# Reordering the opening of a fused decoder-layer kernel, and moving the bf16 copies of its scans from GpSimd to VectorE

## The edit

It does five things. (1) `k6` uses the rows `gC`, `gD` as scratch and not `h2`. With that `h0` 0 to 5 wait for less, and the loads of x tiles 0 and 1 of block 1 into `gC`, `gD` come after `k6`, at the end of the opening. (2) In the opening `ub` 4, 5 and `lg` 1 stand ahead of `k5` 1, `h0` 0, 1 ahead of `ub` 6, 7, `h0` 2, 3 ahead of `k6` 0, `lg` 3 ahead of the first GELUs, `h0` 4, 5 behind `zt` 0, and `le` 3 ahead of the last GELUs. (3) The GLU comes right after `zt` 1, the gate-a products (`pa0`) stand ahead of the gate-b products, and the last step (`mg0`) now multiplies gate b and adds. (4) The last x tiles and `ua`, `bi` of block 1 move a few slots earlier. (5) From block 1 on VectorE and not POOL copies the scans to bf16.

```diff
-                    ("lt", 0), ("lt", 1), ("lg", 0), ("k4", 0), ("k5", 0), ("sxm", 0), ("le", 0), ("lc", 2), ("lc", 3), ("ri", 2), ("ri", 3), ("k5", 1), ("sxa", 0), ("sxb", 0), ("ub", 4), ("ub", 5),
-                    ("lg", 1), ("lt", 2), ("lt", 3), ("sxc", 0), ("sxd", 0), ("lc", 4), ("lc", 5), ("sxm", 1), ("g0", 0), ("g0", 1), ("sxa", 1), ("sxb", 1), ("le", 1), ("g0", 2), ("g0", 3), ("ri", 4),
-                    ("ri", 5), ("sxc", 1), ("sxd", 1), ("ub", 6), ("ub", 7), ("lg", 2), ("lt", 4), ("lt", 5), ("lc", 6), ("lc", 7), ("g0", 4), ("g0", 5), ("k6", 0), ("sym", 0), ("le", 2), ("g0", 6),
-                    ("ri", 6), ("ri", 7), ("sya", 0), ("sya", 1), ("h0", 0), ("h0", 1), ("syb", 0), ("syb", 1), ("zt", 0), ("k6", 1), ("sym", 1), ("lg", 3), ("lt", 6), ("lt", 7), ("sya", 2), ("sya", 3),
-                    ("syb", 2), ("syb", 3), ("g0", 7), ("h0", 2), ("zt", 1), ("h0", 3), ("h0", 4), ("le", 3), ("h0", 5), ("h0", 6), ("h0", 7)):
+                    ("lt", 0), ("lt", 1), ("lg", 0), ("k4", 0), ("k5", 0), ("sxm", 0), ("le", 0), ("lc", 2), ("lc", 3), ("ri", 2), ("ri", 3), ("ub", 4), ("ub", 5), ("lg", 1), ("k5", 1), ("sxa", 0),
+                    ("sxb", 0), ("lt", 2), ("lt", 3), ("sxc", 0), ("sxd", 0), ("lc", 4), ("lc", 5), ("sxm", 1), ("g0", 0), ("g0", 1), ("sxa", 1), ("sxb", 1), ("le", 1), ("g0", 2), ("g0", 3), ("ri", 4),
+                    ("ri", 5), ("h0", 0), ("h0", 1), ("ub", 6), ("ub", 7), ("lg", 2), ("sxc", 1), ("sxd", 1), ("lt", 4), ("lt", 5), ("lc", 6), ("lc", 7), ("g0", 4), ("g0", 5), ("h0", 2), ("h0", 3),
+                    ("k6", 0), ("sym", 0), ("le", 2), ("g0", 6), ("ri", 6), ("ri", 7), ("lg", 3), ("sya", 0), ("sya", 1), ("syb", 0), ("syb", 1), ("zt", 0), ("h0", 4), ("h0", 5), ("k6", 1), ("sym", 1),
+                    ("lt", 6), ("lt", 7), ("le", 3), ("sya", 2), ("sya", 3), ("syb", 2), ("syb", 3), ("g0", 7), ("zt", 1)):
         add(kind, 0, i)
-        if (kind, i) == ("g0", 0):
-            add("xl", 1, 0)
-            add("xl", 1, 1)
-    for kind, b, i in (("xl", 1, 2), ("xl", 1, 3), ("pb0", 0, 0), ("pb0", 0, 1), ("xq", 1, 0), ("pb0", 0, 2), ("xq", 1, 1), ("xs", 1, 0), ("pb0", 0, 3), ("pb0", 0, 4), ("xs", 1, 1), ("pb0", 0, 5),
-                       ("xt", 1, 0), ("pb0", 0, 6), ("pb0", 0, 7), ("glm", 0, 0), ("gle", 0, 0), ("gle", 0, 1), ("xt", 1, 1), ("glm", 0, 1), ("gle", 0, 2), ("gle", 0, 3)):
+    for kind, b, i in (("xl", 1, 0), ("xl", 1, 1), ("glm", 0, 0), ("gle", 0, 0), ("gle", 0, 1), ("glm", 0, 1), ("gle", 0, 2), ("gle", 0, 3), ("h0", 0, 6), ("h0", 0, 7), ("xq", 1, 0), ("xq", 1, 1), ("xl", 1, 2), ("xl", 1, 3),
+                       ("pa0", 0, 0), ("pa0", 0, 1), ("pa0", 0, 2), ("xs", 1, 0), ("pa0", 0, 3), ("pa0", 0, 4), ("xs", 1, 1), ("pa0", 0, 5), ("xt", 1, 0), ("pa0", 0, 6), ("pa0", 0, 7), ("xt", 1, 1)):
...
-            plan(n, (("M6", (("xq", 2),)), ("W0", (("xs", 2), ("xq", 3))), ("W1", (("xt", 2), ("xs", 3))),
-                     ("W2", (("xt", 3),)), ("W3", (("ua", 0),)), ("F2", (("ua", 1), ("bi", 0), ("ua", 2), ("ub", 0))), ("F3", (("ua", 3), ("bi", 1), ("ub", 1), ("lc", 0))), ("F4", (("lc", 1), ("ub", 2), ("ri", 0))),
+            plan(n, (("M2", (("xq", 2), ("xq", 3))), ("M4", (("xs", 2),)), ("M5", (("xt", 2),)), ("M6", (("xs", 3),)), ("W0", (("xt", 3),)),
+                     ("W2", (("ua", 0),)), ("W3", (("ua", 1), ("bi", 0))), ("F2", (("ua", 2), ("ub", 0))), ("F3", (("ua", 3), ("bi", 1), ("ub", 1), ("lc", 0))), ("F4", (("lc", 1), ("ub", 2), ("ri", 0))),
...
                 elif kind == "xl":
-                    if b == 1 and i >= 2:
+                    if b == 1 and i < 2:
+                        e.wait_ge(set_v, SET_V["out"])
+                    elif b == 1:
                         e.wait_ge(gout_a, 4)
+                        e.wait_ge(xq_a, 4 + i - 1)
...
-                elif kind == "le":
-                    v0 = 8 * (4 * b + i)
-                    if i == 0 and b > 0:
-                        e.wait_ge(*fill_of(("pb", b - 1, 7)))
+                elif kind == "le" and b == 0:
+                    v0 = 8 * i
...
-                    if i == 2:
-                        e.wait_ge(set_v, SET_V["out"])
+                    if i in (0, 6):
+                        e.wait_ge(set_v, SET_V["out" if i else "E"])
...
-                    p3, p4 = h2_f[:, 0:1024], h2_f[:, 1024:2048]
+                    p3, p4 = gC[:], gD[:]
...
                         e.tensor_copy(out=carry_lru[:, m:m + 1], in_=lru_buf(b, m, 2)[:, TB - 1:TB]).then_inc(lru_v, 1)
+                    if b > 0 and i == 0:
+                        e.wait_ge(*fill_of(("pb", b - 1, 7)))
+                    if b > 0:
+                        for m in tiles:
+                            e.tensor_copy(out=blk(A3, m), in_=lru_buf(b, m, 2)).then_inc(a3_done, 1)
...
-                    t = gate0(i)
-                    e.wait_ge(*drain_of(("ga", b, i)))
-                    e.wait_ge(*fill_of(("pa", b, i)))
-                    e.scalar_tensor_tensor(out=t, in0=t, scalar=1.0, in1=bank_of(("pa", b, i)), op0=ALU.add, op1=ALU.mult).then_inc(drained_by(("pa", b, i)), 1)
+                    e.wait_ge(*drain_of(("pa", b, i)))
                     e.wait_ge(*drain_of(("pb", b, i)))
-                    e.wait_ge(*drain_of(("pa", b, i)))
                     if i > 0:
                         e.wait_ge(mrg_v, i)
-                    e.tensor_tensor(out=blk(hid, i), in0=t, in1=gate1(i), op=ALU.add).then_inc(mrg_v, 1)
+                    e.tensor_tensor(out=blk(hid, i), in0=t, in1=gate0(i), op=ALU.add).then_inc(mrg_v, 1)
```

42 lines of the change are left out of this document (23 added, 19 removed).

## The program it belongs to

```python
h = rms_norm(x, g_mix); z = h @ w_in + b_in          # u_a 512, u_b 1024, gate_a 1024, gate_b 1024 columns
y_a = s5_mixer(u_a, ...)                             # complex diagonal state space model, GELU, GLU
y_b = rglru_mixer(u_b, ...)                          # conv of width 4, gates r and i, h = a*h + b*x scan
merged = gate_a * (y_a @ w_a_out) + gate_b * (y_b @ w_b_out)
x = x + merged @ w_o
x = x + (silu(h2 @ w_ffn_gate) * (h2 @ w_ffn_up)) @ w_ffn_down      # h2 = rms_norm(x, g_ffn)
gate_p = sigmoid(rms_norm(x, g_ple_gate) @ w_ple_gate + b_ple_gate)
x = x + gate_p * rms_norm(p @ w_ple, g_ple)
return rms_norm(x, g_final)
```

## Baseline

| | |
|---|---|
| median of 3 executions | 1226.46 us (1225.63 to 1227.74) |
| profiled execution | 1230.47 us |
| its span on the slowest core | 1228.8 us (cores: 1211.2 to 1228.8) |
| TensorE matmul busy | 1021.5 us, 83% |
| VectorE busy | 646.5 us, 53% |
| ScalarE busy | 509.7 us, 41% |
| GpSimd busy | 172.9 us, 14% |
| mean granted TensorE clock, core 6 | 0.932 of full speed |

### Its profile

How to read it: one execution, slowest core, us unless ns; L and a number is a source line. 1 busy time by engine, 2 the same in 40 slices (tenths; PEclk the granted TensorE clock), 3 DMA queues, 4 the chain that set the end, 5 groups by cost and what they waited for, 6 DMA issues and landing times.

```text
span 1228.8 us, 18327 instructions; the slowest of 8 cores (1211.2 to 1228.8 us)
## 1 busy us (share of the span) xinstructions
PE 1021.5 (83%) x5824; PEld 481.4 (39%) x5824; DVE 646.5 (53%) x959; ACT 509.7 (41%) x735; POOL 172.9 (14%) x301
## 2 busy tenths in 40 slices
...
GB/s 217 205 199 93 146 170 202 198 151 231 172 83 140 217 186 138 206 194 152 218 204 154 206 113 152 308 97 206 139 103 120 146 189 257 133 177 151 106 95 69
DMA packets 85421, 204.07 MB, mean 166 GB/s; under 512 B 33168, under 2 KB 36304, under 8 KB 85328
## 3 DMA queue, kind: packets, MB, share of 16 engines
...
## 4 chain that ended last, share of the span: by engine, by line
PE 55%; DVE 13%; issue 11%; ACT 9%; DMA 6%; SPq 3%; POOL 2%; DVEq 0%; ACTq 0%; POOLq 0%
PE ps L804 28%; PE ps L979 5%; PE ps L952 5%; PE ps L1009 4%; DMA u_rows<-w 3%; PE ps L964 3%; PE ps L989 3%; DVE lcx L1353 2%; SPq L667 2%; PE ps L811 2%; DMA slot<-w_bf 1%; PE ps L999 1%; ACT hm L1020 1%; POOL A L766 1%; ACT L1111 1%
## 5 line engine op out<-in xcount | busy, mean ns | idle before, releaser
L804 PE MATMUL ps<-h,slot 128*128 128x512 bf16 x1216 | 279.1, 389 | 18.8 <-ACT ftmp L1020 17.9
L804 PE MATMUL ps<-hm,slot 128*128 128x512 bf16 x896 | 224.9, 403 | 22.3 <-DMA slot<-w_bf 9.5
L804 PEld LDWEIGHTS ps<-h,slot 128*128 128x128 bf16 x1216 | 119.8, 100 | 170.5 <-issue 37.4
L1484 DVE TENSOR_TENSOR hid<-ftmp,ps 128x512 bf16<-128x512 f32 x88 | 59.2, 684 | 190.9 <-ACT ftmp L1020 130.2
L804 PEld LDWEIGHTS ps<-hm,slot 128*128 128x128 bf16 x896 | 89.3, 102 | 141.0 <-issue 52.6
L1020 ACT ACTIVATE ftmp<-ps 128x512 f32<-128x512 f32 x88 | 51.3, 597 | 92.3 <-PE ps L804 58.6
L979 PE MATMUL ps<-slot,hid 128*128 128x512 bf16 x384 | 87.5, 384 | 2.1 <-DVE hid L1484 2.1
L1020 ACT ACTIVATE hid<-ps,hcol 128x512 f32<-128x512 f32 x58 | 39.2, 685 | 114.9 <-PE ps L804 114.9
L1353 DVE SCALAR_TENSOR_TENSOR lcx<-a2r,colp_sb,lcx 128x512 f32<-128x512 bf16 (+1 forms) x96 | 74.2, 773 | 10.3
L720 POOL TENSOR_SCALAR rcol<-stat 128x1 f32<-128x1 f32 x80 | 20.8, 260 | 399.5 <-ACT hid L1144 148.7
L715 POOL DMA_DIRECT2D slot<-wall x64 | 35.8, 562 | 273.1 <-PE ps L804 203.4
...
## 6 DMA issues: line engine op xcount, KB each, us to landing
slot<-w_bf SPq DMA_DIRECT2D x185, 512.0 KB, 5.4
slot<-wall POOLq DMA_DIRECT2D x63, 512.0 KB, 12.0
w_bf<-slot SPq DMA_DIRECT2D x52, 512.0 KB, 10.4
x_res<-x SPq DMA_DIRECT2D x16, 512.0 KB, 9.8
out<-x_res SPq DMA_DIRECT2D x16, 512.0 KB, 3.4
w_bf<-wall POOLq DMA_DIRECT2D x11, 512.0 KB, 17.9
stmp<-x SPq DMA_DIRECT2D x10, 512.0 KB, 7.0
gB<-gains SPq DMA_DIRECT2D x8, 512.0 KB, 7.3
```

Of the source, the lines that this page charges most:

```text
L804: mm = e.matmul(bank, lhsT=w[:, c0 + k * step:c0 + k * step + 128], rhs=rhs(k), start=(k == 0), stop=(k == kt - 1))
L1484: e.tensor_tensor(out=blk(hid, i), in0=F(i % 2), in1=bank_of(("fu", b, i)), op=ALU.mult).then_inc(drained_by(("fu", b, i)), 1)
```

## Forecast, written ahead of the run

VectorE's queue was taken to bound the opening up to `k6`, TensorE from 174.09 to about 204 us, then VectorE the merge. Terms -8.3 - 7.6 + 1.6 + 1.0 = -13.3 us gave 1213.2 us, range 1205 to 1223.

## Measured

Run time went down by 1.5%.

| | before | changed |
|---|---|---|
| median | 1226.05 us (4 executions) | 1209.21 us (4) |
| ratio | | 0.9849, 95% interval 0.9819 to 0.9878 |
| profiled execution | 1230.47 us | 1204.75 us |
| span of its slowest core | 1228.8 us (core 6) | 1203.1 us (core 7) |
| VectorE / GpSimd busy | 646.5 / 172.9 us | 655.0 / 147.7 us |

The change made the kernel faster by 1.5%, 16.8 us by the medians; forecast were 13.3 us and 1213.2.

What follows compares the result with a forecast made beforehand.

Steps and rivals of the forecast that it cites:

- (a): Opening, `ub` 4, 5 and `lg` 1 ahead of `k5` 1: VectorE's 5.02 us wait goes, 4.4 us won there.
- (e): Opening's tail, GLU and merges up to `wo`: TensorE sets the rate, `wo` 0 starts at 208.8, 8.3 us won.
- (g): Scan copies on VectorE: 0.42 us each, 1.6 us lost in block 0's feed-forward, 1.0 later; bounds 0 and 7.7.
- (h): Block 0's feed-forward, `ri` stall: copy no longer behind POOL's weight load, earlier `bi` doing the same; 7.6 us won.
- rival 5: Whole kernel: the feed-forward stall is replaced by another and the opening gives 2 us; about 1226 us, chance 0.06.
- (b): Opening, `h0` 0, 1 ahead of `ub` 6, 7: cold matmuls leave 1.5 us of the 4.4 won.
- (c): Opening, `k6` using `gC`, `gD` as scratch: same instructions and SBUF operands, 0 us.
- (d): Opening, `lg` 3 ahead of GELU, `zt` 0 and `h0` 4, 5 ahead of `sym` 1: this part alone loses 2.3 us.
- (f): End of opening, later loads of block 1's x tiles: taken as 0 us, at worst 7.5 late for tiles 2, 3.
- rival 6: Block 1's x loads in series make it slower, deciding from a 27 us landing time; 1236 us at 30, chance 0.08.

Runs made afterwards that it cites:

- e5: The changed kernel with `h0` 0, 1 put behind `ub` 6, 7 and `lg` 2: ratio 0.9942 to the kernel before.
- e6: The changed kernel with `k6` 1 and `sym` 1 ahead of `zt` 0 and `h0` 4, 5: ratio 0.9911 to the kernel before.
- e12: The changed kernel with `h0` 0, 1 behind `ub` 6, 7, `lg` 2 and `k6` 1, `sym` 1 ahead of `zt` 0, `h0` 4, 5: 1223.53 us.
- e13: The kernel of e12 unaltered, run again on another chip: 1219.21 us, ratio 0.9899 to the kernel before.
- e4: The changed opening and merge alone, with block 1's steps in their old slots and copies on POOL: 1214.69 us, ratio 0.9896 to the kernel before.
- e7: The changed kernel with block 1's `xq`, `xs`, `xt`, `ua`, `bi` back in their old slots: 1225.65 us, ratio 0.9985 to the kernel before.
- e9: The changed kernel with the split merge in its old order, gate-b products before gate-a: ratio 0.9938 to the kernel before.
- e1: The kernel before with only the scan copies from block 1 on moved to VectorE: 1224.44 us, ratio 0.9982.
- e8: The changed kernel with each VectorE copy made twice, the second waiting for the first: 1234.19 us, ratio 0.9871 to the kernel before.
- e11: The changed kernel unaltered, run once more on another chip: 1227.14 us, ratio 0.9879 to the kernel before.
- e3: The changed kernel with all copies back on GpSimd (POOL): 1217.41 us, ratio 0.9922 to the kernel before.
- e2: The kernel before with block 1's `bi` 0 and `ua` 1 one slot earlier, copies still on POOL: 1226.76 us, ratio 0.9993.

## Review

### Why the prediction was right or wrong

The time, 1209.2 for 1213.2, lay in the range, and the mechanisms of (a), (e), (g) and (h) are the ones that the runs show. Several sizes were off, and the part that `bi` was given in (h) was wrong. Two sums were slips: the terms of the bound in (g) add up to 7.5, not 7.7, and rival 5 to 1227.1, not 1226. Neither touches the forecast.

**(a)** Right. `sxa` 1 at 106.79 less 1.7, against about 106; the `ri` stall ended at 118.59 less 1.7 = 116.9, forecast 117.6.

**(b)** Right on its place: `lc` 6 at 127.19 less 1.7 = 125.5, forecast 126.5, behind the wait of 4 us; `k6` 0 at 132.5, forecast 133.7. That the wait costs what it lasts was too simply put: e5 removed it, and of the 3.9 us 2.7 were there at `zt` 1 and none in the mean span.

**(c)** Right, 0: from `k6` to `sym` 0 it took 8.45 us in both kernels (135.00 to 143.45, 134.22 to 142.67). `sym` 0 came 2.3 us earlier (mean of 8), forecast 1.3.

**(d)** Right: `zt` 1 was evicted at 177.4, less 1.7 = 175.7, forecast 176.3. The price of 2.3 us held at `zt` 1 only: with `sym` 1 first (e6) it came 2.6 us earlier (means of 8, 172.5 and 175.1), but `wo` 0 only 1.6 and the end not at all; with (b) undone too (e12, e13), the span was 5 us shorter. What the sum left out is that time won in the opening can be lost again in the pace of the matmuls behind it.

**(e)** The mechanism was right, the term mis-sized. `wo` 0 started at 212.6 against 218.6 (means of 8), 6.0 us won, not 8.3, with the wait of 3.06 as forecast (3.1). On core 7 it took 35.6 us from the eviction of `zt` 1 to `wo` 0, and not 32.5. The 3.1 more stand in the rows: the 16 matmuls of the GLU took 5.18 us, not the 3.5 priced at full clock, and TensorE waited 1.38 for an `xs`. On the other side, `wo` then kept its clock: 16 in 3.61 and 32 in 7.07 us (0.22 each), where 32 took 9.91 before: 2.8 us that the sum lacked. And 2.9 us of `xs` and `xt` were only moved from behind `wo` to ahead of it (e4, e7). The opening taken alone is worth 10.6 us (e4), and 7.1 us hang on pa ahead of pb (e9).

**(f)** Right. The tiles were issued at 158.94 and 159.37 us and landed in 13.5 and 19.5 us; tiles 2 and 3 in 7.6. No engine waited for tiles 0 and 1. ScalarE waited 1.84 us for tile 3 at its square sum (198.14), up to 0.84 on four other cores, and VectorE for none at `xs`. The landing time stayed well under the 27 us from which rival 6 decides.

**(g)** The price of the copy was right to the digit, 0.42 us, and the row of 256 and that of 1024 columns had it between them. The trace agrees with the rule of the Trainium skill, "VectorE: DVE Perf Modes", The perf-mode tier table, that a float32 copy in SBUF goes at two elements a cycle. What the copies cost in VectorE's queue was mis-sized in its distribution: at `sym` 0 0.1 us more wait (9.99 against 9.89), not 0.8, but probably more than 1.0 later: e1 gave back 4.7 us of 6.5 after block 0, in part by more waits for loads, and e8 paid 3 there for 24 more casts. The bound of 7.7 held: 24 more casts cost 6.0.

The rule of the Trainium skill on the shared port, "SBUF — State Buffer", Who interferes with whom, would have shown as casting loads held back. TensorE waited 0.0 us for `slot<-wall` from 230 to 400 us, where these loads stand beside block 1's copies, in the changed kernel and with twice the copies in e8. The loads issued from 270 to 320 us landed in 14.8 us in e8 and in 13.7 in e11, those from 320 to 400 in 8.9 and 10.4 (medians). No run here shows a loss by that rule.

**(h)** The stall went as forecast, and its cause was the one named (e3). Its size depends on what stands beside it: as a mean over cores 8.5 us in the kernel before and 7.1 in e4, with block 1's old slots, 11.8 in e2 and 12.0 in e3, with `bi` early. The copies are worth 2.4 us alone (e1), 1.9 with the new opening (e7 against e4), and 8.1 with the new opening and slots (e3); (g) and (h) together said 5.0. Of the 6.2 us between the last two, 4.9 are the stall's own length. Wrong was "SP's write and read of u go out 12 to 14 us sooner": the second write did (261.09 against 276.72), but its read-back came at 285.67, 1.8 us sooner than 287.45; and e2 shows that this step helps nothing. With the copies on POOL the new slots cost 1.3 us (e3 against e4); with them on VectorE they gain 4.9 (e7), for a reason that I had not seen and can't fully name.

**The sum** of -13.3 came close partly by luck. By the experiments -17.4 is made of 10.6 for the opening (e4; 8.3 in the sum), 1.9 for the copies (5.0 in the sum) and 4.9 for the slots, which had no term: the 3.1 us too many of the copies made up for part of the 7.2 that were missing.
